# Value products of two attention steps in one visit

## The chip, the cores and the metric

The kernel runs on one core of one Trainium2 chip, as one launch. The metric is the device time of the whole program in microseconds; lower is better. The kernel before took 3414.58 us in the median of three runs (3405.83 to 3418.07).

## What is computed

One inference step of a decoder layer: a prompt of 4096 tokens and eight single new tokens pass one RMSNorm and one input projection, then three groups of heads (attention with forget gates, a state-space scan, cross attention to a memory), then an output projection and a final norm. The change touches the prompt's attention with forget gates alone: six heads of 64 columns, causal, with the running sum of log forget values added to the scores.

```python
def fox_attend(q, c_q, q_pos, k, v, c_k):
    s = jnp.einsum('bqhd,bkhd->bhqk', q, k).astype(jnp.float32) * (HEAD_DIM ** -0.5)
    s = s + jnp.swapaxes(c_q, 1, 2)[..., :, None] - jnp.swapaxes(c_k, 1, 2)[..., None, :]
    causal = jnp.arange(k.shape[1])[None, :] <= q_pos[:, None]
    s = jnp.where(causal, s, -jnp.inf)
    p = jax.nn.softmax(s, axis=-1)
    return jnp.einsum('bhqk,bkhd->bqhd', p.astype(v.dtype), v)
```

## The kernel before

The prompt's attention is the function `fox_prompt`. Its engines' programs are written out by hand in the order in which they run, and meet through semaphores; nothing is scheduled by a tool.

**Tiling.** The 4096 queries of a head are eight blocks b of 512, the keys eight groups r of 512, each of four tiles of 128 keys. A *step* is one pair (b, r) with r at most b, so a head has 36 steps, numbered 0 to 35 in the order (0,0), (1,0), (1,1), (2,0) and so on; a block b ends with its step (b, b), on the diagonal, where tiles are narrower. The six heads follow each other without a pause.

**A first pass finds the row maxima.** For each 128 queries and each group of keys TensorE makes a score tile of lower precision (line L1425, `bank<-kone,qone`, with a mask in L1428), into one of three banks of PSUM, and VectorE reduces it to its maxima (L1186, `pm`). These tiles belong to blocks two or more ahead; the table `COUNTS` deals them out, four to six to each of steps 1 to 25, and `NEXT` gives those of the next head's first three blocks to steps 30 to 35. Steps 26 to 29 have none. The maxima of a block become a row through a transpose on TensorE (L1405, `nm`), a copy on VectorE (L1195, `mrow`) and a DMA, and enter the scores as one more contraction row.

**A step on TensorE** (`body` under `block.tensor`): four score tiles, each two matmuls (L1494, L1495) and on the diagonal a mask (L1498), with the step's first-pass tiles between them; a step with a first pass uses two score banks, one without it four. Then, at some steps, a transpose of maxima or of the next head's keys (L1399). Then `sums(h, st - 1)`: the four value products of the step before (L1445, `bank<-p,v_tok`, each recorded as two matmuls; 64 output columns, so two products lie side by side in the array). Then at some steps `totals` (L1465), which adds up the sums of probabilities of a group of up to four steps, and `fold` (L1476), which brings a block's halves together. I call the value products between two runs of score matmuls a *visit*; before, each step has one, 36 a head.

**ScalarE** takes the exponential of each score tile (L1332) into the tile `p`, which has room for two steps (`PS = 2 * KG`), and copies finished sums and turned keys (L1313, L1319, L1306) out of PSUM. Before the first tile of a step it waits until the value products and pair sums of the step two before are done.

**VectorE** at step st: at the fourth step after a block's end the normalisation of that block (L1199, L1201, with the gating L1208 behind the first maximum); the step's maxima (L1186); the pair sums of the step before (L1220, L1221, `p_pairs`: two probability tiles added, kept for six steps); at steps 2, 6, 9, 14, 18, 24 and 29 a split of queries in high and low parts (L1167, L1169, L1170); rows and key copies.

So the lines that matter are those of `sums`, and in TensorE's `body` the line `sums(h, st - 1)`; a first-pass tile waits for the maxima three tiles before it (`bank_free`).

Of the kernel before, what the change touches and what calls it, by code (L numbers as in the profile page):

```python
# [39 lines left out]
NF, WF = 6, 384  # L40
# [15 lines left out]
def at(per, i, n):  # L56

    return per * (i + 1) + n
# [838 lines left out]
def fox_prompt(nc, c, k_out, v_out):  # L897
# [3 lines left out]
    NB = T // 512  # L901
    NT = T // P
    KG = 4
# [1 line left out]
    LASTB = NB - 1  # L905
    QS = 4
    SB, XB, NPRE, TB, OB, DB = 2, 2, 3, 5, 6, 7
    PS = 2 * KG
    HQ = 256
    k_h = k_out.rearrange("l o (t p) h d -> (l o h) p t d", p=P)  # L910
    v_h = v_out.rearrange("l o (g t p) h d -> (l o h) g p t d", p=P, t=KG)
# [9 lines left out]
    steps = [(b, r) for b in range(NB) for r in range(b + 1)]  # L921
    NST = len(steps)
    NMN = KG * NST
    begins = [steps.index((b, 0)) for b in range(NB)]
    ends = [steps.index((b, b)) for b in range(NB)]
# [13 lines left out]
    at_ = 0  # L939
# [39 lines left out]
    NGR = len(groups)  # L979
    group_of = {st: n for n, g_ in enumerate(groups) for st in g_}  # L980
    last_group = [group_of[ends[b]] for b in range(NB)]
    TOTAL = {(g_[-1] + 2) % NST: n for n, g_ in enumerate(groups)}
    NPS = 12

    with ExitStack() as s:
# [312 lines left out]
        @block.scalar  # L1298
        def _(act):
            act.sem_inc(ex, NMN)  # L1300
            act.sem_inc(o_copied, NB)
            act.sem_inc(d_copied, NB)

            def k_turned(h, g):
                act.wait_ge(ktr, NG * h + g + 1)
                act.activation(kst[:, 512 * g:512 * (g + 1)], c.bank[TB][:], ACT.Copy).then_inc(kst_done, 1)  # L1306

            def copy_sums(h, b, st):

                act.wait_ge(pv, at(NMN, h, KG * (st - 1)))  # L1310
                if not (isinstance(h, int) and h == 0 and b < 2):
                    act.wait_ge(folded, NB * h + b - 1)
                act.activation(osb[:, b % 2], c.bank[OB][:], ACT.Copy).then_inc(o_copied, 1)  # L1313

            def copy_totals(h, b):
                act.wait_ge(totaled, at(4 * NGR, h, 4 * (last_group[b] + 1) if b >= 0 else 0))
                if not (isinstance(h, int) and h == 0 and b == 0):
                    act.wait_ge(folded, NB * h + b)
                act.activation(dsb[:], c.bank[DB][:], ACT.Copy).then_inc(d_copied, 1)  # L1319

            def body(h, is_first, last):
                for st, (b, r) in enumerate(steps):
                    for i in range(KG):
                        n = KG * st + i
                        if i == 0 and r == 0:
                            act.wait_ge(kone_done, 2 * (NG * h + b + 1))
                        if i == 0:
                            act.wait_ge(pv, at(NMN, h, KG * (st - 1)))
                            act.wait_ge(paired, at(2 * NST, h, 2 * (st - 1)))
                        act.wait_ge(sc, NMN * h + n + 1)  # L1330
                        q0 = q_from(st, i)
                        act.activation(p[:, n % PS, q0:512], c.bank[score_bank[n]][:, q0:512], ACT.Exp,  # L1332
                                       bias=ncol[:, KG * r + i:KG * r + i + 1]).then_inc(ex, 1)
                        if i == 1 and st in COPY:
                            if COPY[st] < LASTB:
                                copy_sums(h, COPY[st], st)
                            elif not is_first:
                                copy_sums(h, -1, st)
                        if i == 1 and st in FOLD:
                            if FOLD[st] < LASTB:  # L1340
                                copy_totals(h, FOLD[st])
                            elif not is_first:
                                copy_totals(h, -1)
                        if i == 1 and st == NST - 1 and not last:
                            k_turned(h + 1, NG - 2)
                    if not last and st in TURN:
                        k_turned(h + 1, TURN[st])
                if not last:
                    k_turned(h + 1, NG - 1)

            def high_q(b):
                act.wait_ge(q_in[b % 2], 32 * (b // 2 + 1))
                act.activation(qhi[:, b, :], q2[:, b % 2, :], ACT.Copy).then_inc(q_part, 1)
                act.wait_ge(q_part, 2 * b + 1)
                if b == 0:
                    act.wait_ge(qone_set, 2)
                act.activation(qone[0:HD, b, :], qhi[0:HD, b, :].bitcast(F32), ACT.Copy).then_inc(q_part, 1)

            def k_first(g):
                src = c.bank[OB + g % 2]  # L1360
                act.wait_ge(ktr, g + 1)
                act.activation(kst[:, 512 * g:512 * (g + 1)], src[:], ACT.Copy).then_inc(kst_done, 1)
                act.activation(kone[0:HD, 512 * g:512 * (g + 1)], src[0:HD, :], ACT.Copy).then_inc(kone_done, 2)

            high_q(0)
            k_first(0)
            high_q(1)
            k_first(1)
            k_first(2)
            high_q(2)  # L1370
            k_first(3)
            high_q(3)
            for g in range(4, NG):
                k_first(g)
            act.wait_ge(ncol_set, 1)
            heads(act, body)
            copy_sums(NF, -1, 1)
            copy_totals(NF, -1)

        @block.tensor  # L1380
        def _(pe):
# [98 lines left out]
            def body(h, is_first, last):  # L1480
                use = (h, ("rows", 2))
                for st, (b, r) in enumerate(steps):
                    if r == 0:
                        pe.wait_ge(m_in[b % QS], 16 * (NB // QS * h + b // QS + 1))
                    ahead, n0, n1 = first.get(st, (0, 0, 0))
                    if last and ahead:
                        n1 = n0
                    cut = cuts(n0, n1)
                    for i in range(KG):
                        n, j = KG * st + i, KG * r + i  # L1490
                        q0 = q_from(st, i)
                        bank = c.bank[score_bank[n]]
                        bank_free(h, "score", n)
                        pe.matmul(bank[:, q0:512], kst[:, j * P:(j + 1) * P], qhi[:, b % QS, q0:512], start=True, stop=False)  # L1494
                        mm = pe.matmul(bank[:, q0:512], kone[0:HD + 1, j * P:(j + 1) * P], qlo[0:HD + 1, b % QS, q0:512],  # L1495
                                       start=False, stop=True)
                        if r == b:
                            mm = pe.matmul(bank[:, q0:q0 + P], c.identb[:], c.mask_kq[:], start=False, stop=True,  # L1498
                                           skip_group_check=True)
                        mm.then_inc(sc, 1)  # L1500
                        first_pass(h + ahead, cut[i], cut[i + 1])
                        if i == 0 and st == NST - 1 and not last:
                            bank_t_free(*use)
                            turn_k(h + 1, NG - 2)
                            use = (h + 1, ("keys", NG - 2))
                    if st in ROWS_MID:
                        bank_t_free(*use)
                        maxima_to_rows(h, ROWS_MID[st])
                        use = (h, ("rows", ROWS_MID[st]))
                    if not last and (st in TURN or st == NST - 1):  # L1510
                        g = TURN.get(st, NG - 1)
                        bank_t_free(*use)
                        turn_k(h + 1, g)
                        use = (h + 1, ("keys", g))
                    if st or not is_first:
                        sums(h, st - 1)
                    if st in TOTAL and (groups[TOTAL[st]][-1] < st or not is_first):
                        totals(h, TOTAL[st] - (0 if groups[TOTAL[st]][-1] < st else NGR))
                    if st in FOLD and (FOLD[st] < LASTB or not is_first):
                        fb = FOLD[st] if FOLD[st] < LASTB else -1  # L1520
                        bank_t_free(*use)
                        fold(h, fb)
                        use = (h, ("fold", fb))
                    if not last and st in ROWS_END:
                        bank_t_free(*use)
                        maxima_to_rows(h + 1, ROWS_END[st])
                        use = (h + 1, ("rows", ROWS_END[st]))
# [28 lines left out]
            pe.wait_ge(w_set, 8)  # L1556
            pe.wait_ge(kone_done, 2 * NG)
            heads(pe, body)
            sums(NF, -1)
            totals(NF, -1)  # L1560
            pe.wait_ge(o_norm, at(NB, NF, -1))
            fold(NF, -1)
# [1131 lines left out]
```

## Time and profile before

| | |
|---|---|
| median of 3 runs | 3414.58 us |
| profiled execution | 3408.44 us, span 3406.4 us |
| granted TensorE clock, whole span | 0.951 |
| prompt attention in the span | 1121.86 to 2414.56 us |
| busy over the span: TensorE, VectorE, ScalarE | 92%, 59%, 29% |
| value products (L1445), 1728 matmuls | 402.6 us busy |
| first-pass maxima (L1186), 864 reductions | 525.4 us busy, 640 ns each |
| exponentials (L1332), 864 | 532.7 us busy, 653 ns each |

TensorE's busy time counts a matmul that has been issued and stands in the pipeline. In the table a line's busy time is that of its own instructions, which overlap with those of other lines. Only the second third of the span, the prompt attention, is touched by the change; its six heads take about 217 us each and look alike.

### The profile page before, as it was taken

What the parts mean: (1) busy time and instruction counts of PE and PEld (TensorE: products, weight loads), DVE (VectorE), ACT (ScalarE), POOL (GpSimd) and SP (SyncE); (2) the same over time, 40 slices, a digit from 0 to 9 for tenths busy, and PEclk for the clock granted to TensorE, in tenths of its full rate; (3) what the DMA queues carried; (4) which work ended last, traced back from release to release, by engine and by line L of the source; (5) the groups of instructions that cost most, each with busy time, mean ns of one, the idle gap of its engine ahead of it and who ended that gap; (6) DMA issues with size and microseconds to landing.
All of it is one profiled execution on the core that took longest, in us unless ns stands there. A gap on an engine that the chain in (4) does not pass through costs nothing. (4 is left out here: it accounts for less than half of the span.)

```text
span 3406.4 us, 43038 instructions
## 1 busy us (share of the span) xinstructions
PE 3137.2 (92%) x14908; PEld 2121.3 (62%) x14908; DVE 2003.0 (59%) x3301; ACT 988.5 (29%) x1969; POOL 695.6 (20%) x1307
## 2 busy tenths in 40 slices
PE   7999999999996999999999999999676896599998
PEld 6888888888775545454554454544343553388886
DVE  6434434434366887877778778786377564534443
ACT  1111111111112445444454444544233111122221
POOL 3474875875780000000000000000000000000000
PEclk9999999999997999999999999999877787699999
DMA  6545545545476202001020010100211786344541
GB/s 197 174 144 193 181 151 190 188 145 190 135 233 173 50 15 47 21 24 40 19 47 22 21 43 19 31 18 4 71 62 56 202 224 200 95 131 125 151 136 60
DMA packets 363217, 359.88 MB, mean 106 GB/s; under 512 B 178052, under 2 KB 305772, under 8 KB 363012
## 3 DMA queue, kind: packets, MB, share of 16 engines
q1 hardware_dynamic: 296226, 264.36, 27.0%
q10 hardware_dynamic: 61872, 74.09, 6.4%
q0 software_dynamic: 4928, 18.96, 1.4%
q8 instruction: 111, 1.82, 0.2%
q14 instruction: 80, 0.66, 0.1%
HBM read 257.61 MB, written 99.61 MB: 105 GB/s over the span
## 5 line engine op out<-in xcount | busy, mean ns | idle before, releaser
L1332 ACT ACTIVATE p<-bank,ncol 128x512 f32<-128x512 f32 (+1 forms) x864 | 532.7, 653 | 691.7 <-PE bank L1495 467.7
L1186 DVE TENSOR_REDUCE pm<-bank 128x1 f32<-128x512 f32 (+2 forms) x864 | 525.4, 640 | 198.3 <-PE bank L1425 155.4
L783 PE MATMUL bank<-xhi,whi 128*128 128x512 f32 x1024 | 412.2, 403 | 15.9 <-DVE wlo L614 14.8
L783 PE MATMUL bank<-xhi,wlo 128*128 128x512 f32 x1024 | 405.8, 396 | 0.0
L783 PE MATMUL bank<-xlo,whi 128*128 128x512 f32 x1024 | 404.8, 395 | 0.0
L1445 PE MATMUL bank<-p,v_tok 128*64 128x512 f32 (+2 forms) x1728 | 402.6, 572 | 0.9 <-ACT o_parts L1313 0.5
L1494 PE MATMUL bank<-qhi,kst 128*128 128x512 f32 (+1 forms) x864 | 375.3, 434 | 6.7 <-ACT p L1332 5.4
L1425 PE MATMUL bank<-kone,qone 66*128 66x512 f32 (+2 forms) x864 | 338.7, 409 | 19.5 <-DVE pm L1186 15.3
L1495 PE MATMUL bank<-qlo,kone 65*128 65x512 f32 (+1 forms) x864 | 328.5, 380 | 0.0
L1494 PEld LDWEIGHTS bank<-qhi,kst 128*128 128x128 f32 x864 | 163.3, 189 | 209.8 <-issue 128.2
L612 DVE CAST whi<-wraw 128x3072 fp32r<-128x3072 f32 (+2 forms) x64 | 106.6, 1665 | 293.9 <-PE bank L783 275.5
L1221 DVE TENSOR_TENSOR p_pairs<-p 128x512 f32<-128x512 f32 (+2 forms) x432 | 256.2, 623 | 33.7 <-ACT p L1332 33.0
L1636 POOL TENSOR_TENSOR mem_rstd<-mem_rin,minus_half 128x2 f32<-128x2 f32 x1 | 0.7, 726 | 1342.9 <-DVE mem_rin L1648 1342.9
L783 PEld LDWEIGHTS bank<-xhi,whi 128*128 128x128 f32 x1024 | 193.8, 189 | 63.1 <-DVE wlo L614 16.5
L783 PEld LDWEIGHTS bank<-xhi,wlo 128*128 128x128 f32 x1024 | 193.6, 189 | 45.5
L783 PEld LDWEIGHTS bank<-xlo,whi 128*128 128x128 f32 x1024 | 194.3, 190 | 42.7
L1445 PEld LDWEIGHTS bank<-p,v_tok 128*64 128x64 f32 x1728 | 116.8, 136 | 167.0 <-issue 118.8
L1425 PEld LDWEIGHTS bank<-kone,qone 66*128 66x128 f32 x864 | 165.9, 195 | 81.9 <-DVE pm L1186 50.3
L614 DVE TENSOR_TENSOR wlo<-wraw,whi 128x3072 fp32r<-128x3072 f32 (+2 forms) x64 | 203.3, 3177 | 2.2
L2592 PE MATMUL bank<-wo_hi,mx_hi 128*128 128x512 f32 x512 | 203.1, 397 | 0.8 <-DVE wo_raw L2510 0.8
L292 POOL TENSOR_TENSOR st_part<-st_part,sp_turns 128x64 f32<-128x64 f32 (+3 forms) x360 | 196.7, 546 | 28.2
L2592 PE MATMUL bank<-wo_lo,mx_hi 128*128 128x512 f32 x512 | 200.3, 391 | 0.0
(396 smaller groups left out, 4840.2 us busy)
## 6 DMA issues: line engine op xcount, KB each, us to landing
wraw<-in_w_in SPq DMA_DIRECT2D x40, 1536.0 KB, 7.2
x_tok<-in_x_prompt SPq DMA_DIRECT2D x32, 512.0 KB, 5.5
wraw<-in_w_in SPq DMA_DIRECT2D x16, 1024.0 KB, 5.8
gate_t<-fstage ACTq DMA_DIRECT2D x64, 256.0 KB, 2.8
mx_x<-in_x_prompt SPq DMA_DIRECT2D x32, 512.0 KB, 3.7
out_y_prompt<-mx_xo ACTq DMA_DIRECT2D x32, 512.0 KB, 4.1
wraw<-in_w_in SPq DMA_DIRECT2D x8, 1560.0 KB, 8.3
ssm_consts<-st_part POOLq DMA_DIRECT2D x12, 1024.0 KB, 5.4
```

What stands on the lines that cost most here:

```text
L292: self.done(self.pool.tensor_tensor(out, x, y, op))
L612: dve.tensor_copy(hi, raw).then_inc(whi_done, 1)
L614: dve.tensor_tensor(wlo[:, slot, :, 0:w], raw, hi.bitcast(F32), ALU.subtract).then_inc(wlo_done, 1)
L783: mm = pe.matmul(dst, lhsT, rhs, start=(k == 0 and ws is whi and xs is xhi), stop=(k == KD - 1 and ws is wlo))
L1186: dve.tensor_reduce(pm[:, b % 2, r, ch:ch + 1], c.bank[XB + n % NPRE][:, 0:w], AX.X, ALU.max).then_inc(pre_max, 1)
L1221: dve.tensor_tensor(out[:, q1:512], p[:, n % PS, q1:512], p[:, (n + 1) % PS, q1:512], ALU.add).then_inc(paired, 1)
L1332: act.activation(p[:, n % PS, q0:512], c.bank[score_bank[n]][:, q0:512], ACT.Exp, bias=ncol[:, KG * r + i:KG * r + i + 1]).then_inc(ex, 1)
L1425: mm = pe.matmul(bank[:, 0:w], qone[:, b % QS, q], kone[:, 512 * ch:512 * ch + w], start=True, stop=True)
L1445: pe.matmul(c.bank[OB][rows, q0:512], v[:, KG * r + i, :], p[:, (n0 + i) % PS, q0:512], start=(r == 0 and q0 == 0), stop=(r == b and i >= ...
L1494: pe.matmul(bank[:, q0:512], kst[:, j * P:(j + 1) * P], qhi[:, b % QS, q0:512], start=True, stop=False)
L1495: mm = pe.matmul(bank[:, q0:512], kone[0:HD + 1, j * P:(j + 1) * P], qlo[0:HD + 1, b % QS, q0:512], start=False, stop=True)
L2592: mm = pe.matmul(c.bank[4 + 2 * (t % 2) + h][:], ms_[:, j, k, t * P:(t + 1) * P], ws_[:, k, 512 * h:512 * (h + 1)], start=(k == 0 and ws_ ...
```

## The change

TensorE no longer computes the value products of each step in the step behind it. Steps of a block are taken in pairs (with a single one where the block has an odd number of steps), and the products of both are done in one visit, in the step behind the second. That makes 20 visits a head. `p` has room for four steps, and ScalarE waits for the step four before instead of two before. The totals of a group of steps come three steps after its last step instead of two, where the block's end leaves room for it: they move from step 20 to 21, 26 to 27 and 33 to 34; the others stay at steps 1, 2, 4, 7, 11, 15, 16, 22 and 29. The instructions of VectorE and ScalarE and their order are the same as before.

```diff
-    PS = 2 * KG
+    PS = 4 * KG
...
-    TOTAL = {(g_[-1] + 2) % NST: n for n, g_ in enumerate(groups)}
+    LATE = 3
+    total_at = [g_[-1] + (LATE if g_[-1] + LATE <= ends[steps[g_[0]][0]] + 1 else 2) for g_ in groups]
+    TOTAL = {at_ % NST: n for n, at_ in enumerate(total_at)}
+    assert len(TOTAL) == NGR
+    pairs_of_steps = [list(range(begins[b] + r, min(begins[b] + r + 2, ends[b] + 1))) for b in range(NB) for r in range(0, b + 1, 2)]
+    SUMS = {(g_[-1] + 1) % NST: [st - (NST if g_[-1] + 1 >= NST else 0) for st in g_] for g_ in pairs_of_steps}
...
                         if i == 0:
-                            act.wait_ge(pv, at(NMN, h, KG * (st - 1)))
-                            act.wait_ge(paired, at(2 * NST, h, 2 * (st - 1)))
+                            act.wait_ge(pv, at(NMN, h, KG * (st - 3)))
+                            act.wait_ge(paired, at(2 * NST, h, 2 * (st - 3)))
...
-                    if st or not is_first:
-                        sums(h, st - 1)
+                    for old in SUMS.get(st, ()):
+                        if old >= 0 or not is_first:
+                            sums(h, old)
...
-            sums(NF, -1)
+            for old in SUMS[0]:
+                sums(NF, old)
```

The visits now stand at steps 0, 1, 3, 5, 6, 8, 10, 12, 14, 15, 17, 19, 21, 23, 25, 27, 28, 30, 32 and 34. Line numbers behind the change are five higher up to the totals and folds.

TensorE, from the third score tile of step 18 (head 0) into step 19, before: `qhi,kst` and `qlo,kone` are the score matmuls, `kone,qone` the first pass, `p,v_tok` the value products.

```order
L1495 MATMUL bank<-qlo,kone 128x512
L1425 MATMUL bank<-kone,qone 128x512
L1494 MATMUL bank<-qhi,kst 128x512
L1495 MATMUL bank<-qlo,kone 128x512
L1425 MATMUL bank<-kone,qone 128x512
L1428 MATMUL bank<-mask_qk,identb 128x128
L1445 MATMUL bank<-p,v_tok 64x512 x4
L1494 MATMUL bank<-qhi,kst 128x512
L1495 MATMUL bank<-qlo,kone 128x512
L1425 MATMUL bank<-kone,qone 128x512
L1494 MATMUL bank<-qhi,kst 128x512
```

The same place on TensorE after the change.

```order
L1500 MATMUL bank<-qlo,kone 128x512
L1430 MATMUL bank<-kone,qone 128x512
L1499 MATMUL bank<-qhi,kst 128x512
L1500 MATMUL bank<-qlo,kone 128x512
L1430 MATMUL bank<-kone,qone 128x512
L1433 MATMUL bank<-mask_qk,identb 128x128
L1499 MATMUL bank<-qhi,kst 128x512
L1500 MATMUL bank<-qlo,kone 128x512
L1430 MATMUL bank<-kone,qone 128x512
L1499 MATMUL bank<-qhi,kst 128x512
```

The four value products between the steps are gone: step 19's scores follow step 18's directly. On TensorE at the end of step 19, after the change:

```order
L1499 MATMUL bank<-qhi,kst 128x512
L1500 MATMUL bank<-qlo,kone 128x512
L1430 MATMUL bank<-kone,qone 128x512 x2
L1410 MATMUL bank<-ident,nm 4x128
L1450 MATMUL bank<-p,v_tok 64x512 x8
L1499 MATMUL bank<-qhi,kst 128x512
```

Eight products stand there now, where the row of before has four (`x4`): those of steps 17 and 18.

TensorE at the end of step 31 (head 0), with what an instruction waits for, before: `ident,khl` are the transposes of the next head's keys, `ident,nm` the transpose of maxima, into the same bank.

```order
L1425 MATMUL bank<-kone,qone 128x256 [waits pre_max]
L1428 MATMUL bank<-mask_qk,identb 128x128
L1399 MATMUL bank<-ident,khl 128x128 [waits khl_done,o_norm]
L1399 MATMUL bank<-ident,khl 128x128 x3
L1445 MATMUL bank<-p,v_tok 64x512 [waits exp_done] x4
L1405 MATMUL bank<-ident,nm 4x128 [waits nm_done,kst_done]
L1494 MATMUL bank<-qhi,kst 128x512 [waits exp_done]
```

The same place on TensorE after the change.

```order
L1430 MATMUL bank<-kone,qone 128x256 [waits pre_max]
L1433 MATMUL bank<-mask_qk,identb 128x128
L1404 MATMUL bank<-ident,khl 128x128 [waits khl_done,o_norm]
L1404 MATMUL bank<-ident,khl 128x128 x3
L1410 MATMUL bank<-ident,nm 4x128 [waits nm_done,kst_done]
L1499 MATMUL bank<-qhi,kst 128x512 [waits exp_done]
```

The transpose of maxima, which waits for `kst_done` (ScalarE's copy of the turned keys), now stands right behind the transposes of the keys.

## Rows read from the trace of the kernel before

**Rows 1.** Windows, whole stage: start:end, length, busy per engine (instructions), clock, DMA.

```profile
1121.86:2414.56 1292.70, 1267.15 (x6186) 642.99 (x6189) 982.58 (x1823) 591.83 (x999) 0.00 (x0) 1.00 0.11 27
```

**Rows 2.** Timeline, TensorE, end of step 22: start, us, instruction, count.

```profile
1690.69 0.63 PE L1425 MATMUL bank<-kone,qone 66*128 66x512 f32 x2
1691.26 1.94 PE L1445 MATMUL bank<-p,v_tok 128*64 128x512 f32 x8
...
1694.11 0.50 PE L1494 MATMUL bank<-qhi,kst 128*128 128x512 f32 x1
1694.45 0.40 PE L1495 MATMUL bank<-qlo,kone 65*128 65x512 f32 x1
1694.68 0.40 PE L1425 MATMUL bank<-kone,qone 66*128 66x512 f32 x1
```

**Rows 3.** Timeline, weight loads inside one visit (step 23).

```profile
1697.80 0.14 PEld L1445 LDWEIGHTS bank<-p,v_tok 128*64 128x64 f32 x2 [0.29 <-issue]
1698.23 0.14 PEld L1445 LDWEIGHTS bank<-p,v_tok 128*64 128x64 f32 x2 [0.29 <-issue]
```

**Rows 4.** Timeline, VectorE, steps 18 and 19.

```profile
1664.60 1.76 DVE L1199 RECIPROCAL rec<-bank 128x256 f32<-128x256 f32 x1 [0.85 <-PE bank L1476]
...
1672.28 3.07 DVE L1186 TENSOR_REDUCE pm<-bank 128x1 f32<-128x512 f32 x5
1675.27 1.28 DVE L1221 TENSOR_TENSOR p_pairs<-p 128x512 f32<-128x512 f32 x2
```

**Rows 5.** Timeline, TensorE, steps 18 and 19.

```profile
1664.49 0.50 PE L1494 MATMUL bank<-qhi,kst 128*128 128x512 f32 x1
...
1667.97 1.94 PE L1445 MATMUL bank<-p,v_tok 128*64 128x512 f32 x8
...
1673.05 1.06 PE L1425 MATMUL bank<-kone,qone 66*128 66x512 f32 x2
...
1674.15 1.94 PE L1445 MATMUL bank<-p,v_tok 128*64 128x512 f32 x8
1676.02 0.50 PE L1494 MATMUL bank<-qhi,kst 128*128 128x512 f32 x1
```

**Rows 6.** Timeline, VectorE and TensorE, step 10.

```profile
1617.77 2.80 DVE L1186 TENSOR_REDUCE pm<-bank 128x1 f32<-128x512 f32 x5
...
1619.25 1.50 PE L1445 MATMUL bank<-p,v_tok 128*64 128x512 f32 x8
```

**Rows 7.** Timeline, VectorE and TensorE, step 25.

```profile
1707.62 2.47 DVE L1186 TENSOR_REDUCE pm<-bank 128x1 f32<-128x512 f32 x4
...
1708.86 1.94 PE L1445 MATMUL bank<-p,v_tok 128*64 128x512 f32 x8
```

**Rows 8.** Timeline, VectorE and TensorE, end of step 2 and step 3.

```profile
1567.24 0.68 DVE L1170 TENSOR_TENSOR qlo<-q,qhi 64x512 fp32r<-64x512 f32 x1
1568.57 1.76 DVE L1199 RECIPROCAL rec<-bank 128x256 f32<-128x256 f32 x1 [0.65 <-PE bank L1476]
...
1573.34 1.29 PE L1445 MATMUL bank<-p,v_tok 128*64 128x512 f32 x7
```

**Rows 9.** Timeline, TensorE and ScalarE, end of step 31.

```profile
1740.57 1.94 PE L1445 MATMUL bank<-p,v_tok 128*64 128x512 f32 x8
1740.68 0.60 ACT L1306 ACTIVATE kst<-bank 128x512 fp32r<-128x512 f32 x1 [0.17 <-PE bank L1399]
...
1742.44 0.27 PE L1405 MATMUL bank<-ident,nm 128*4 128x128 f32 x1
```

**Rows 10.** Windows, step 3 of heads 2 and 4.

```profile
1568.45:1575.64 7.19, 6.55 (x35) 3.90 (x33) 7.00 (x14) 3.06 (x5) 0.00 (x0) 1.00 0.29 73
2001.51:2010.31 8.80, 8.15 (x35) 4.59 (x33) 7.08 (x14) 3.06 (x5) 0.00 (x0) 0.81 0.24 61
```

**Rows 11.** Waits in the stage: who waited for whom, us, times, longest.

```profile
ACT p L1332 <- DVE p_pairs L1221: 56.0, 23, 2.8
...
PE bank L1476 <- DVE mrow L1195: 3.4, 6, 0.6
```

## The prediction

> **What bounds the kernel now.** I read the windows of the prompt-attention stage first, since the diff touches nothing else. From the first score matmul of head 0 to the end of the last head it lasts 1292.70 us; TensorE is busy for 1267.15 of them, VectorE for 982.58, ScalarE for 591.83 [rows 1]. TensorE's digits stay at 9 in all these slices of the page, so every gap removed from its row looks like time gained. But a busy TensorE row also covers matmuls that stand waiting. So the second view is the timeline of single steps, TensorE and VectorE side by side, where the reader is to see which of the two is late at which step.
>
> A step is four score tiles with four to six first-pass matmuls between them, then the value products of the step before ("a visit"). The first pass has three banks: the fourth first-pass matmul of a step waits for the first maximum of that same step on VectorE (in steps with four or five). VectorE runs a fixed row: maxima of the step, pair sums of the step before, and at some steps a normalisation or a split of queries. Its instructions and their order are the same in the changed program; so are ScalarE's.
>
> **What one visit costs TensorE.** Score matmuls follow each other every 0.23 us (1694.45 to 1694.68). The two before a visit take 0.57 us until the visit starts, 0.10 more than two such pitches. After it the first score matmul takes 0.34 us, 0.11 more [rows 2]. A full visit takes 1.87 us from its start to the next score matmul (1674.15 to 1676.02 [rows 5]), while inside it one product follows another every 0.43 us [rows 3], so four more products put on to a running visit cost 4 x 0.425 = 1.70. A visit taken away whole and done in the next one gives 0.17 + 0.10 + 0.11 = 0.38 us; the two marks around it overlap by rounding, I take 0.36.
>
> The Trainium skill ("TensorEngine Tiling (Array Packing)", Key Properties) gives a reason for such a price: changing the tiling mode drains the engine. By that rule alone every removed visit is a gain, and the sum would be that of the first rival below; rows 4 and 5 speak against it.
>
> **The change, part by part.** Of the 16 visits a head that go, seven (steps 2, 4, 7, 11, 16, 22, 29) leave the totals of pair sums standing at the same place, so TensorE still changes mode there: only 1.87 - 1.70 = 0.17 goes. Nine (steps 9, 13, 18, 20, 24, 26, 31, 33, 35) go whole. What stood beside them decides.
>
> *Steps 18 and 19* are the clearest. VectorE starts the normalisation at 1664.60, just after the fold; from there it never pauses: two maxima around the gating, two more, the pair sums, then the split of queries, then the five maxima of step 19 from 1672.28, 0.60 apart (3.07 for five, the last 0.67) [rows 4]. The fourth and fifth first-pass matmuls of step 19 wait for the first and second of these (1672.95 and 1673.55): TensorE issues them from 1673.05 on and reaches the visit at 1674.15 [rows 5]. The visit in step 18, from 1667.97 on, was done in time in which TensorE would have waited. After the change VectorE's row is the same, begun by the same fold; TensorE reaches the visit at the same 9.66 us after the step's start (1664.49) and it is 1.70 longer. Price: +1.70, not -0.36.
>
> *Steps 9 and 10*: the same shape. The maxima of step 10 start at 1617.77, the second (of a narrow tile) ends near 1618.78; the visit starts at 1619.25 [rows 6] and could start some 0.1 earlier: +1.6. *Steps 24 and 25*: first maximum done at 1707.62 + 0.68 = 1708.30, the visit at 1708.86 [rows 7]: +1.65.
>
> *Steps 2 and 3*: the fold at the end of step 2 comes 1.87 earlier, but VectorE splits queries until 1567.92, so its reciprocal moves from 1568.57 by 0.65 only; the visit (1573.34) moves by the same 0.65 and is 1.70 longer: +1.05 [rows 8]. Not in head 0, which has no earlier head to normalise.
>
> *Steps 31, 33, 35* (not in the last head): TensorE transposes keys into the bank that the transpose of maxima then needs; ScalarE copies it out from 1740.68 to 1741.28. Today the visit at 1740.57 covers that and the transpose comes at 1742.44 [rows 9]. After the change it follows at about 1741.33: the wait leaves 0.76 of the 1.87 us that the visit took. The step shortens by 1.1, the next visit grows by 1.70: +0.6 each, +1.8.
>
> *Steps 13, 14 and 20, 21*: same working with 0.60 a maximum from the step's start: the fifth first-pass matmul comes 0.7 late; +0.4 and +0.3, between -0.36 (no wait) and +1.70 (all of it).
>
> Gains: steps 7 and 8: today the fold of step 8 stands 0.6 for VectorE's copy of the maxima's row (six waits, 3.4 us on TensorE [rows 11]); the longer visit hides that, -0.17 - 0.6. Steps 26, 27, without a first pass and with four score banks: -0.36. The other five of the totals' steps (4, 11, 16, 22, 29): VectorE has over 0.3 us in hand before the next first pass, -0.17 each, -0.85.
>
> One full head: 1.70 + 1.6 + 1.65 + 1.05 + 1.8 + 0.7 - 0.78 - 0.36 - 0.85 = +6.5. Head 0 has 1.2 less. The last head splits no queries for a next one at 18 and 24 (-2.45) and turns no keys (-1.8): +2.25. Sum: 4 x 6.5 + 5.3 + 2.25 = +33.5 us.
>
> The probabilities kept for four steps: ScalarE stood 56.0 us in 23 waits for pair sums [rows 11]; that goes. In steps 18 and 19 such a wait holds TensorE 0.29 us, but the first pass behind it waits longer for VectorE. I count 0, with 0 to -5 for all of them. The totals moved by a step (20 to 21, 26 to 27, 33 to 34) cost what they cost; pair sums have six steps' room, and their reuse waits fall due after the moved totals: 0.
>
> **The clock.** Twice in this stage the granted clock fell: in step 3 of heads 4 and 5. In head 4 that step took 8.80 us at a mean of 0.81, in head 2 7.19 at 1.00 [rows 10] (1.2 GHz for a part of the step instead of 2.4): about +1.65 each. Before each drop TensorE had waited for maxima, about 1.3 us in that step. The change makes 21 such places with 2 us or more of waiting (step 3 five times, step 10 six, 19 and 25 five each). At the share the trace shows, 2 of 5, that is 8.4 drops, 14 us, less the 3.3 already there: +10.5. Bounds: 0 (no drop, -3.3) and 21 (+31).
>
> The Trainium skill ("TensorE: Matmul & The Clock Gate", A second HAM failure mode: psum-queue depth-cycling) warns of this: short idles between groups of matmuls while banks cycle let the clock fall again and again. The trace agrees so far as step 3 goes; that every long wait brings a drop is the third rival.
>
> Sum: 33.5 + 10.5 = +44. The profiled execution took 3408.4 us (span 3406.4), 6.2 below the median of the three runs; 3408.4 + 44 = 3452, on the median 3459. I take 3456, and put the rivals, too, 3.5 above the profiled execution's base.
>
> **Rivals.**
> 1. *Visits are pure cost.* If TensorE alone set the pace, a head would win 7 x 0.17 + 9 x 0.36 = 4.4, six heads 27 us: 3385. For it: TensorE at 98% of the stage [rows 1]. Against it: rows 4 and 5, where VectorE has no gap for 11 us. It decides only if VectorE's maxima come 1.7 us earlier at 18 and 24 than I read.
> 2. *A wash.* The waits for VectorE are as I say in two of the steps, but the freed ScalarE (the 5 us) and the key turns, if TensorE's transposes don't wait, give back the rest: +33.5 - 9 - 5, without drops, less the 3.3: +16, about 3428.
> 3. *A drop at every long wait*: +33.5 + 31 = +65, about 3477.
>
> **How the numbers follow.** A difference under 0.5% (17 us) can't be told from none here. Forecast 0.62 (3432 to 3474), rival 1 0.08, rival 2 0.13, rival 3 0.17. Rival 2 lies mostly within the bound (0.10) and a little above it. Faster 0.08, same 0.10, slower 0.82. For 8 in 10 the range takes the forecast's own and most of rival 3, and a part of rival 2: 3424 to 3486.
>
> **What would show it.** In the changed profile: visits of 3.56 us (1.87 + 1.70) where the products are full; step 18 directly followed by step 19's scores, and TensorE standing before step 19's fourth and fifth first-pass matmuls until VectorE's first two maxima, the visit still near 9.7 us after step 18's start; pairs 9-10, 18-19, 24-25 longer by 1.6 to 1.7 each; in step 31 the transpose of maxima right behind ScalarE's key copy; the other pairs shorter by 0.2 to 0.8; new spells of clock 0.5 around steps 3, 10, 19 and 25. It is wrong if VectorE shows a pause between the fold of step 17 and step 19's second maximum, or if the stage is shorter than 1292.70 us.

## The result and the profile after

The changed kernel took 3480.58 us in the median of five runs (3473.14 to 3487.58), the kernel before 3414.58: a ratio of 1.019, 95% interval 1.017 to 1.021. It is slower, by 66 us. The forecast was 3456, from 3424 to 3486; the third rival, a fall of the clock at every long wait, had 3477.

The profiled execution has a span of 3482.3 us, 75.9 more than before. All of the difference lies in the prompt attention. Its window after the change, in the columns of [rows 1], then those of step 3 and of step 10 in head 2:

```profile
1122.34:2494.66 1372.32, 1300.51 (x6186) 664.27 (x6189) 974.73 (x1823) 592.93 (x999) 0.00 (x0) 0.96 0.11 26
1596.37:1609.14 12.77, 11.10 (x42) 5.70 (x40) 8.38 (x17) 3.06 (x5) 0.00 (x0) 0.73 0.16 41
1646.30:1656.51 10.21, 8.50 (x32) 3.95 (x30) 7.62 (x17) 2.68 (x4) 0.00 (x0) 0.83 0.22 52
```

The stage is 79.6 us longer. What follows behind it, which the change does not touch, came out 4.2 us shorter; over the eleven profiled executions of this document that part varies by 8 us, so differences of stages and differences of medians agree only to about that much. VectorE and ScalarE are about as busy as before (974.73 and 592.93 us); the mean clock fell from 1.00 to 0.96. Step 3 took 7.19 us in this head before [rows 10].

Steps 18 and 19 of head 2 on TensorE after the change answer to [rows 5]; the last column tells the idle time in front of an instruction and what ended it:

```profile
1700.38 0.50 PE L1499 MATMUL bank<-qhi,kst 128*128 128x512 f32 x1
...
1706.45 0.40 PE L1500 MATMUL bank<-qlo,kone 65*128 65x512 f32 x1
1708.91 1.27 PE L1430 MATMUL bank<-kone,qone 66*128 66x512 f32 x2 [2.06 <-DVE pm L1191]
1709.97 0.42 PE L1410 MATMUL bank<-ident,nm 128*4 128x128 f32 x1
1710.32 5.01 PE L1450 MATMUL bank<-p,v_tok 128*64 128x512 f32 x16
1715.25 0.50 PE L1499 MATMUL bank<-qhi,kst 128*128 128x512 f32 x1
```

TensorE is through with the score matmuls of step 19 early, stands idle for 2.06 us until the first maximum of step 19, and reaches the visit 9.94 us after step 18's start (9.66 before). The visit of 16 recorded matmuls then lasts 4.93 us. VectorE's row beside it answers to [rows 4]:

```profile
1700.50 1.76 DVE L1204 RECIPROCAL rec<-bank 128x256 f32<-128x256 f32 x1 [2.57 <-PE bank L1481]
...
1706.78 0.42 DVE L1172 CAST qhi<-q 128x512 fp32r<-128x512 f32 x1
...
1708.18 3.06 DVE L1191 TENSOR_REDUCE pm<-bank 128x1 f32<-128x512 f32 x5
```

From the reciprocal to the five maxima it takes 7.68 us, as before (1664.60 to 1672.28). The same visit of 16 matmuls in step 17, at full clock, lasts 3.48 us up to the fold:

```profile
1695.94 3.65 PE L1450 MATMUL bank<-p,v_tok 128*64 128x512 f32 x16
1699.42 0.60 PE L1481 MATMUL bank<-o_parts,halves_w 128*64 128x256 f32 x4
```

Step 31 answers to [rows 9]: the transpose of maxima now waits for ScalarE's copy of the keys.

```profile
1784.27 0.60 ACT L1311 ACTIVATE kst<-bank 128x512 fp32r<-128x512 f32 x1 [0.18 <-PE bank L1404]
...
1784.92 0.27 PE L1410 MATMUL bank<-ident,nm 128*4 128x128 f32 x1 [0.69 <-ACT kst L1311]
```

TensorE's own waits in the stage (us, times, longest), before:

```profile
PE bank L1425 <- DVE pm L1186: 13.1, 29, 0.5
```

After, with ScalarE's wait for pair sums as the third line (56.0 us in 23 waits before [rows 11]):

```profile
PE bank L1430 <- DVE pm L1191: 55.5, 60, 2.1
PE bank L1410 <- ACT kst L1311: 10.3, 15, 0.7
ACT p L1337 <- DVE p_pairs L1226: 44.6, 24, 5.6
```

I cut both traces at the first score matmul of each step and compared pairs of steps. A *spell* is a stretch at clock 0.5 (1.2 GHz). The differences in one full head (head 2, in us; the other heads with a head on both sides agree within 0.1, except where spells of another length fell into them, after or before the change):

| steps | forecast without the clock | after | time at clock 0.5, after |
|---|---|---|---|
| 2, 3 | +1.05 | +3.72 | 6.8 us |
| 4, 5 / 11, 12 / 16, 17 / 22, 23 | -0.17 each | -0.15 / -0.16 / -0.11 / -0.13 | 0 |
| 7, 8 | -0.78 | -0.90 | 0 |
| 9, 10 | +1.6 | +3.36 | 3.4 us |
| 13, 14 | +0.4 | +0.50 | 0 |
| 18, 19 | +1.70 | +3.34 | 3.4 us |
| 20, 21 | +0.3 | +0.45 | 0 |
| 24, 25 | +1.65 | +4.67 | 6.8 us |
| 26, 27 | -0.36 | -0.34 | 0 |
| 29, 30 | -0.17 | -0.29 | 0 |
| 31, 32 / 33, 34 / 35, 0 | +0.6 each | +0.60 / +0.61 / +0.68 | 0 |

All 21 places named in the prediction have a spell: 13 of 3.4 us and eight of 6.8 us. In head 0 pair 2-3 got 0.79 longer without a spell, where the prediction saw no cost.

### The profile page after: what moved, and what is told of

It reads as the page before. It is cut to its first block and busy times, and to the rows that moved or that the text cites. A ratio compares the mean times of both kernels' runs of the same rounds, so it can differ in the third digit from the quotient of the medians.

```text
span 3482.3 us, 43038 instructions
## 1 busy us (share of the span) xinstructions
PE 3167.3 (91%) x14908; PEld 2139.4 (61%) x14908; DVE 1994.7 (57%) x3301; ACT 990.3 (28%) x1969; POOL 692.2 (20%) x1307
## 5 line engine op out<-in xcount | busy, mean ns | idle before, releaser
L1450 PE MATMUL bank<-p,v_tok 128*64 128x512 f32 (+2 forms) x1728 | 418.7, 613 | 0.0
L1430 PE MATMUL bank<-kone,qone 66*128 66x512 f32 (+2 forms) x864 | 349.3, 422 | 62.0 <-DVE pm L1191 57.7
L1450 PEld LDWEIGHTS bank<-p,v_tok 128*64 128x64 f32 x1728 | 134.1, 148 | 225.1 <-issue 203.7
L2599 PE MATMUL bank<-wo_hi,mx_lo 128*128 128x512 f32 x512 | 200.1, 391 | 0.0
```

What stands on the lines that cost most here:

```text
L1430: mm = pe.matmul(bank[:, 0:w], qone[:, b % QS, q], kone[:, 512 * ch:512 * ch + w], start=True, stop=True)
L1450: pe.matmul(c.bank[OB][rows, q0:512], v[:, KG * r + i, :], p[:, (n0 + i) % PS, q0:512], start=(r == 0 and q0 == 0), stop=(r == b and i >= ...
L2599: mm = pe.matmul(c.bank[4 + 2 * (t % 2) + h][:], ms_[:, j, k, t * P:(t + 1) * P], ws_[:, k, 512 * h:512 * (h + 1)], start=(k == 0 and ws_ ...
```

## The experiments

The theory: a visit taken out of a step gives its price only where TensorE would not have waited there; in steps 9, 18, 24 and 2 VectorE's row sets when the next visit starts, and the waits bring the clock down. Against it stand: double visits cost by themselves; the clock falls for another reason than the wait.

**Only the pairs with slack.** The seven pairs that got shorter keep their common visit, the other steps have their own again; against the changed kernel:

```diff
-    total_at = [g_[-1] + (LATE if g_[-1] + LATE <= ends[steps[g_[0]][0]] + 1 else 2) for g_ in groups]
+    total_at = [g_[-1] + (LATE if g_[-1] == 24 else 2) for g_ in groups]
...
-    pairs_of_steps = [list(range(begins[b] + r, min(begins[b] + r + 2, ends[b] + 1))) for b in range(NB) for r in range(0, b + 1, 2)]
+    PAIRED = (3, 6, 10, 15, 21, 25, 28)
+    pairs_of_steps = [[st_, st_ + 1] if st_ in PAIRED else [st_] for st_ in range(NST) if st_ - 1 not in PAIRED]
```

> Only the seven pairs of steps that got shorter in the changed kernel are kept in one visit: (3,4), (6,7), (10,11), (15,16), (21,22), (25,26), (28,29); all other steps keep a visit of their own, and p keeps its room for four steps. Theory (a removed visit gains its price unless TensorE would have waited for VectorE or ScalarE there): the seven pairs give what they gave in the changed kernel, -0.15, -0.9, -0.17, -0.12, -0.12, -0.34, -0.3 us a head, -2.1 in sum, and nothing else changes: -12.6 us, 3402 us. No new spell of clock 0.5. Rival (the loss comes from the new form as such: longer visits, room in p, moved waits): slower than before here too, by about 7/16 of the 66 us, 3443 us.

Measured 3399.51 us against 3412.84, ratio 0.996 (0.995 to 0.998). The pairs came to -0.15, -0.95, -0.19, -0.14, -0.16, -0.34 and -0.29 in head 2, the unpaired steps there kept their times within 0.03. Against the expectation the profiled execution has new spells, in steps 1 and 6 of head 0 and in step 3 of heads 1 and 3, while one of the two of before is gone. The time came out as forecast all the same. So the form as such costs nothing: the loss lies in the pairs left out here.

**Room for four steps alone.** The kernel before with

```diff
-    PS = 2 * KG
+    PS = 4 * KG
-                            act.wait_ge(paired, at(2 * NST, h, 2 * (st - 1)))
+                            act.wait_ge(paired, at(2 * NST, h, 2 * (st - 3)))
```

(and the same on `pv`).

> The kernel before with room in p for four steps and ScalarE's waits four steps back; every step keeps its own visit. Theory: ScalarE's 23 waits for pair sums (56 us) go, the maxima on VectorE stay late at the same places: 0 to -5 us, 3410 to 3415. Rival (the room or the relaxed waits cost by themselves): over 3420 us.

Measured 3412.52 against 3412.84, ratio 1.000 (0.999 to 1.001). ScalarE's waits for pair sums went down, not away as expected (24.4 us in 11 waits instead of 56.0 in 23), and nothing followed from it:

```profile
ACT p L1332 <- DVE p_pairs L1221: 24.4, 11, 2.5
PE bank L1425 <- DVE pm L1186: 13.1, 29, 0.5
```

TensorE's wait for maxima is the 13.1 us of the kernel before.

**One pair alone, 17 and 18.**

Against the changed kernel, with the same line for `pairs_of_steps` as above:

```diff
+    total_at = [g_[-1] + 2 for g_ in groups]
...
+    PAIRED = (17,)
```

> The kernel before with room for four steps and one pair alone, steps 17 and 18 in one visit in step 19. Theory: as in the changed kernel, pair 18-19 gets +3.35 in five heads and +0.7 in the last, 17.5 us in all, half of it from a spell of clock 0.5 in each of the five: 3430 us. Rival (a double visit saves its price unless other pairs crowd the row): -0.36 a head, 3411 us.

Measured 3431.79 against 3413.53, ratio 1.005 (1.004 to 1.006): +18 us. Pair 18-19 got +4.73, +3.36, +3.41, +4.72, +3.27 and, in the last head, +0.73; all five waits of 2.0 to 2.1 us had a spell. One pair at a wrong place costs a quarter of the whole loss.

**VectorE's row made shorter.**

```diff
-    SPLIT = {2: (0, 4), 6: (0, 5), 9: (0, 6), 14: (0, 7), 18: (1, 0), 24: (1, 1), 29: (1, 2)}
+    SPLIT = {1: (0, 4), 6: (0, 5), 8: (0, 6), 14: (0, 7), 17: (1, 0), 23: (1, 1), 29: (1, 2)}
```

in the changed kernel,

> The changed kernel with the split of queries moved one step earlier at four places (steps 2, 9, 18, 24 to 1, 8, 17, 23), so that VectorE does 1.4 us less between the fold and the next step's second maximum. Theory (the unbroken row on VectorE sets when the double visit starts): pairs 9-10, 18-19, 24-25 get 1.3 to 1.4 us shorter by the row alone and 2-3 about 1.2; the waits fall under those of the kernel before or near them, so most of the 21 spells of clock 0.5 go as well (1.7 us each): 28 + about 36 us less than 3480, so about 3415, from 3408 to 3440 by how many spells stay. Rival (the visits, not VectorE's row, are late): no more change than the same move makes in the kernel before.

and, as a control, in the kernel before:

> Control: the same earlier split of queries in the kernel before, visits as before. TensorE stood for maxima there by some 0.8 us in step 19, 0.2 in 25, 0.6 in 3: both theories expect a little, -3 to -10 us, 3405 to 3412.

The changed kernel came down to 3423.30, ratio to the kernel before 1.003 (1.002 to 1.004); the control to 3412.79, 1.000 (0.999 to 1.001). In the first, the end of step 19 on TensorE:

```profile
1682.25 0.40 PE L1500 MATMUL bank<-qlo,kone 65*128 65x512 f32 x1
1683.31 1.10 PE L1430 MATMUL bank<-kone,qone 66*128 66x512 f32 x2 [0.66 <-DVE pm L1191]
1684.25 0.27 PE L1410 MATMUL bank<-ident,nm 128*4 128x128 f32 x1
1684.45 3.65 PE L1450 MATMUL bank<-p,v_tok 128*64 128x512 f32 x16
1688.04 0.50 PE L1499 MATMUL bank<-qhi,kst 128*128 128x512 f32 x1
```

The pause is 0.66 instead of 2.06 us, the clock stays up, and the pair is 0.33 over the kernel before instead of 3.34; pairs 9-10 and 24-25 likewise 0.32 and 0.33. So the row on VectorE was what set the double visit's start. The 1.4 us do not turn the pair into a gain. The 8 us above the forecast include three new spells at steps 13 and 14, about 1.7 us each, behind an idle time of 0.67 us that had brought none in the changed kernel. The control was forecast to gain 3 to 10 us and gained nothing. There the split, now in step 17, runs from 1666.70 to 1668.18 and past the fold (step 18 starts at 1667.52), and the normalisation follows without a pause; before, it started 0.11 us after the step [rows 4] and [rows 5]:

```profile
1667.50 0.68 DVE L1170 TENSOR_TENSOR qlo<-q,qhi 64x512 fp32r<-64x512 f32 x1
1668.11 1.74 DVE L1199 RECIPROCAL rec<-bank 128x256 f32<-128x256 f32 x1
```

Step 18 took 5.81 us instead of 5.35, step 19 5.75 instead of 6.18. In the changed kernel with the same move the fold comes later, behind a double visit, so that VectorE, done with the split, still waits for it:

```profile
1676.30 1.76 DVE L1204 RECIPROCAL rec<-bank 128x256 f32<-128x256 f32 x1 [1.18 <-PE bank L1481]
```

The control's trace shows one thing more. Step 3 is untouched in it and has the idle times of the kernel before (0.55 and 0.10 us), but it fell in all five heads that follow another one, where it fell in two before. Its window in head 2, to be set beside [rows 10]:

```profile
1569.75:1578.63 8.88, 8.23 (x35) 4.67 (x33) 7.08 (x14) 3.06 (x5) 0.00 (x0) 0.81 0.06 15
```

**TensorE kept at work in the waits.** In the changed kernel, extra score matmuls whose result the real one overwrites:

```diff
+    FILL = {(3, 2): 7, (10, 3): 6, (19, 3): 9, (25, 3): 7}
...
+                        if not (is_first and st == 3) and not (last and st in (19, 25)):
+                            for _ in range(FILL.get((st, i), 0)):
+                                pe.matmul(bank[:, q0:512], kst[:, j * P:(j + 1) * P], qhi[:, b % QS, q0:512], start=True, stop=True)
```

> The changed kernel with TensorE kept at work where it waits for VectorE: 7, 6, 9 and 7 extra score matmuls, whose result is overwritten by the real one, in steps 3, 10, 19 and 25 (not in step 3 of the first head, nor in 19 and 25 of the last), each 0.23 us, about as long as the wait there. VectorE's row and the start of the double visit stay. Theory (the clock falls because TensorE stands still there): the spells of 0.5 at these 21 places go, 1.7 us or more each, 36 to 46 us less: 3434 to 3445; the pairs 9-10, 18-19, 24-25 keep +1.6 to +1.7. Rival (the clock falls for the longer visits or the changed order, not for the wait): spells stay, 3480 us or more.

Measured 3449.35 against 3413.53, ratio 1.010 (1.009 to 1.012): 31 us under the changed kernel, with 151 matmuls more, and 4 us above the 3434 to 3445 that were expected. The whole stage and steps 18 and 19 of head 2 as windows, and the latter on TensorE:

```profile
1124.58:2454.80 1330.22, 1293.77 (x6336) 683.73 (x6340) 973.78 (x1821) 593.17 (x999) 0.00 (x0) 0.99 0.11 26
1685.46:1698.70 13.24, 13.14 (x54) 7.04 (x53) 12.04 (x21) 5.45 (x8) 0.00 (x0) 1.00 0.16 40
```

```profile
1691.20 2.32 PE L1502 MATMUL bank<-qhi,kst 128*128 128x512 f32 x9
...
1693.98 1.09 PE L1431 MATMUL bank<-kone,qone 66*128 66x512 f32 x2
1694.91 0.27 PE L1411 MATMUL bank<-ident,nm 128*4 128x128 f32 x1
1695.12 3.65 PE L1451 MATMUL bank<-p,v_tok 128*64 128x512 f32 x16
1698.70 0.50 PE L1503 MATMUL bank<-qhi,kst 128*128 128x512 f32 x1
```

The visit starts 9.66 us after the step, exactly where it started before the change, and lasts 3.58: the pair is +1.71 over the kernel before. Pairs 9-10 and 24-25 gave +1.71 and +1.72 in this head, pair 2-3 +0.97. Of the 21 places only one, steps 9 and 10 of head 3, still has a spell (6.8 us), and that one starts at the end of step 9, ahead of the filled wait. So both parts are shown apart: the wait moves the visit (+1.7), and TensorE's standing still in it brings the clock down (another 1.6 to 3 us).

**Rows of maxima later.** The pairs with slack plus (30,31) and (32,33), the totals of step 33 in step 34 as in the changed kernel, and

```diff
-    ROWS_END = {31: 0, 33: 1, 35: 2}
+    ROWS_END = {32: 0, 34: 1, 35: 2}
```

> The seven pairs with slack, and (30,31) and (32,33) as well, with the transposes of the next head's first two rows of maxima moved behind the visits of steps 32 and 34. Theory (the 0.6 us a pair lost in the changed kernel is the wait for ScalarE's key copy, no longer covered by a visit): pairs 31-32 and 33-34 come to -0.2 to -0.4 instead of +0.6, so 3 us under the seven pairs alone: 3396 us. Rival (these pairs lose for another reason): +6 us over the seven pairs.

Measured 3400.03 against 3413.53, ratio 0.996 (0.995 to 0.997), the same as without these pairs, where 3 us less were forecast. In the five heads that turn keys, pair 31-32 lost nothing any more (-0.07 to -0.09) and 33-34 lost 0.06 to 0.09 instead of 0.6. The wait for the key copy was the loss; that the rest of the price would come as a gain was wrong.

**The first pass dealt out anew**, with the seven pairs: 6, 6, 4 tiles in steps 1 to 3 instead of 5, 5, 6,

> The seven pairs with slack, and the first pass dealt out as 6, 6, 4 tiles to steps 1, 2, 3 instead of 5, 5, 6. VectorE pauses about 3 us in step 1, and in step 3 it stands between TensorE's first pass and the fold. Theory (waits for VectorE make the time and the falls of the clock in step 3): step 3 about 1.3 us shorter without spells of 0.5, steps 1 and 2 0.2 to 0.3 longer each: -4 us, and 5 more from the spells: about 3390 us. Rival (step 3's spells come by the clock's own turn): 3399 us, spells stay.

and 6, 6, 4, 4, 6, 5, 5 in steps 1 to 7.

> As the kernel with the first pass dealt out 6, 6, 4, but 6, 6, 4, 4, 6 to steps 1 to 5: one first-pass tile less in step 4, where four heads showed a new spell of clock 0.5 (+1.7 us each) after step 3 had none left, and one more in step 5, before which VectorE pauses. Theory: pair 4-5 0.3 to 0.4 us shorter in six heads and its four spells gone: 8 to 9 us under that kernel, 3384 us. Rival (spells come once a head at about this place whatever the wait): they move to step 5 or 6, 3391 us.

Measured 3392.64 against 3413.53, ratio 0.994 (0.993 to 0.995), and 3391.98 against 3414.62, ratio 0.994 (0.992 to 0.996). Both beat both kernels. In the first, step 3 takes 5.79 us at full clock, but four heads have a new spell in step 4. In the second the stage has none from step 2 of head 0 on:

```profile
1123.54:2395.14 1271.60, 1258.50 (x6185) 649.88 (x6189) 977.09 (x1821) 591.75 (x999) 0.00 (x0) 1.00 0.11 28
```

Its stage is 8.9 us shorter than the other's (1280.45) in the profiled executions, as expected. The medians of the runs don't tell the two apart, and the 3384 expected for the second were missed by 8 us: spells come and go from run to run, and the profiled execution of the first was its slowest run (3401.82).

## Why the prediction was right, and where it was off

*The price of a visit*, 0.36 whole and 0.17 where totals stay: steps 26, 27 gave 0.34, the four pairs with totals 0.11 to 0.16. Steps 7, 8 gave 0.90, for the fold's wait went as said.

*The visit behind VectorE's row*: right in place and size. With the clock held up, pairs 9-10, 18-19 and 24-25 cost 1.71 to 1.73, forecast 1.6 to 1.7; pair 2-3 0.97, forecast 1.05. The smaller ones, 13-14 and 20-21, cost 0.50 and 0.45 for 0.4 and 0.3.

*The key copy*: +0.60, +0.61, +0.68 for 0.6 each.

*Head 0*: pair 2-3 cost 0.79 without a spell where nothing was counted. TensorE waits 0.56 us for maxima in its step 3, though no earlier head is normalised there.

*The sum without the clock* was +33.5. The kernel with filled waits keeps all of these terms and is 36 us over the kernel before in the median. Its stage is 37.5 us longer; without the spells (3.3 us before; with filled waits 3.6 at the start of head 0 and 2.2 in head 3) that is 35.0.

*The room in `p`*: 0, inside 0 to -5. But ScalarE's wait for pair sums, said to go, stayed: 44.6 us in 24 waits after the change.

*The clock* is the term that was mis-sized: "At the share the trace shows, 2 of 5, that is 8.4 drops". All 21 places fell, eight of them for a spell of 6.8 us, and each cost 1.6 to 3.0 us. In the profiled executions the stage of the changed kernel lies 42 us above that with filled waits, by the medians the kernel lies 31 us above it, where the forecast had 10.5 and the bound for 21 drops 31. The share was taken from one trace and from shorter waits. In step 3 of the kernel before TensorE is idle for 0.55 and 0.10 us (7.19 - 6.55 in [rows 10]; the prediction put the waits at about 1.3), and with these same idle times the step fell in 19 of 35 cases over seven profiled executions, from 2 to 5 of 5 in each. The new single waits of 1.7 to 2.1 us fell every time. The Trainium skill ("TensorE: Matmul & The Clock Gate", A second HAM failure mode: psum-queue depth-cycling) tells of a kernel whose clock goes up and down for short idles between groups of matmuls while banks cycle; the trace agrees with it at these places, with clock 0.73 to 0.89 over the steps that wait.

The result, 3480.58, lies above the forecast's own 3432 to 3474. The stated range holds it because the range took in most of rival 3: the row's part was foreseen, that the whole fell into the range was in part luck.

Rival 1 fell: 3385 would have needed visits that were pure cost; it holds only in the seven pairs, which gave 13 us. Rival 2 fell by all its parts: the key turns did wait, the freed ScalarE gave nothing, and the clock did fall. Rival 3 had the size right, with the row's part as I forecast it.

Open is what makes a given short wait bring a fall. Idle times of 0.17 and 0.43 us in step 4 did so in four heads of the first of the two last kernels, and not in head 1; in the kernel before, 0.43 us alone in the same step did so in none. The spell in step 1 of head 0 of the changed kernel (+2.9 us) stands in front of the first moved visit. It is in the profiles of all nine kernels whose `p` has room for four steps, and of neither of the two with room for two; no run shows whether the room brings it, and it is not counted above.

## What to carry to other kernels

Before taking work out of a busy engine's row, look at what it would have waited for next: work that fills a wait costs nothing, and moved behind the wait it is paid in full. The waits that such a move opens cost again through TensorE's clock. Moving only what has slack opened no such waits here, and dealing out the other engine's work more evenly took waits away. Merge visits place by place, by the profile, not by a rule over all steps. How often a short wait brings the clock down is read from several traces, not from one: here one had 2 of 5 and another 5 of 5.

## What the runs showed of the hardware

An idle time of TensorE of 1.7 to 2.1 us in an otherwise dense stage went with a spell at 1.2 GHz at 21 of 21 places; with 6 to 9 matmuls of 0.23 us in the same wait a spell is left at 1 of 21, begun ahead of the wait. Idle times of 0.55 and 0.10 us in one step went with a spell in 19 of 35 cases. The spell falls in part on what comes after the wait: the double visit took 4.93 us instead of 3.58. Extra matmuls with no use made the changed kernel 31 us faster, though still 36 us slower than the kernel before.
